# Expert queries' projection: a weight's high part times both operand parts in one 512-column matmul, sums added on VectorE

### Which function is being tuned?

```python
def peer_ffn(xn, wq, sub_keys, u_tab, v_tab):
    q = (xn @ wq).reshape(B, S, PEER_HEADS, 2, PEER_HALF)       # 256 x 2048 times 2048 x 2048
    s = jnp.einsum('bshpd,hpnd->bshpn', q, sub_keys)
    ...                                                          # top 16 of the pairs of each head -> experts, gates
    act = jax.nn.gelu(jnp.einsum('td,tkd->tk', xb, u_tab[eb]))   # gathered rows of u_tab, 128 for each token
    return jnp.einsum('tk,tkd->td', gb * act, v_tab[eb])
```

### What was edited?

The projection calls `multiply_twin` in place of `multiply`. For each quarter, 8 matmuls of 512 columns multiply the high part by both operand parts side by side, and 8 matmuls of 256 columns add the low part times the high operand; each half of a chunk has a bank of its own with two sums. ScalarE copies the first sum of each half (two copies in place of one), and VectorE adds the second one to it (`queries_added`) and frees the banks. VectorE adds chunk j behind its split of the last quarter of chunk j+1; the last chunk's addition stands behind the loop over the quarters, ahead of the rest of group 0's dot products. Two semaphores of the first norm become one, and lists of banks are named that nothing uses.

```diff
-    twin = [[bank[c + 4 * n].rearrange("p (s t) -> p s t", s=2) for n in range(2)] for c in range(2)]
+    def twin_of(*banks):
+        return [bank[n].rearrange("p (s t) -> p s t", s=2) for n in banks]
+
+    twin = [twin_of(0, 4), twin_of(1, 5)]
...
             wait(act, sem("peer_scored"), j - 1)
-            act.activation(qp[:, c], proj[c], ACT.Copy).then_inc(bank_free[c], 1)
+            for n in range(2):
+                ins = act.activation(qp[:, c, n], twin[c][n][:, 0], ACT.Copy)
+            ins.then_inc(sem("half_copied"), 1)
...
         for j in range(2 * 4):
-            multiply(pe, PQ + j // 2, j % 2, att_hi, att_lo, operand="h3" if j == 0 else None,
-                     behind={1 if j == 0 else 0: lambda j=j: behind_first(j)})
+            multiply_twin(pe, PQ + j // 2, j % 2, att_both, before=(lambda q: operand_ready(pe, "h3", q + 1)) if j == 0 else None,
+                          behind={1 if j == 0 else 0: lambda j=j: behind_first(j)})
...
+        def queries_added(j):
+
+            c = j % 2
+            dve.wait_ge(sem("half_copied"), 0 + 8 + j + 1)
+            for n in range(2):
+                ins = dve.tensor_tensor(qp[:, c, n], qp[:, c, n], twin[c][n][:, 1], ALU.add)
+            ins.then_inc(bank_free[c], 1)
+
         def peer_low(n):
 
             split_low(dve, PQ + n // 8, n // 4 % 2, (n % 4,))
+            if n % 4 == 3:
+                queries_added(n // 4 - 1)
...
         for n in range(17, 32):
             peer_low(n)
             if n % 5:
                 dot_row(0, done)
                 done += 1
+        queries_added(7)
         group(0, done)
```

More of the change, by code:

```diff
@@ L367, in hybrid_block @@
     proj = [bank[c].rearrange("p (n t) -> p n t", n=2) for c in range(2)]
-    twin = [[bank[c + 4 * n].rearrange("p (s t) -> p s t", s=2) for n in range(2)] for c in range(2)]
+    def twin_of(*banks):
+        return [bank[n].rearrange("p (s t) -> p s t", s=2) for n in banks]
+    twin = [twin_of(0, 4), twin_of(1, 5)]
+    twin_qk = [twin_of(0, 2), twin_of(1, 3)]
+    twin_r = [twin_of(0, 5), twin_of(1, 5)]
+    twin_xq = [twin_of(0, 3), twin_of(1, 5)]
     w_landed = [sem(f"w_landed{s}") for s in range(2 * UQ)]
@@ L456, in multiply, with multiply_twin @@
                 behind[q]()
-    def multiply_twin(pe, p, c, both, before=None, behind={}, freed=None):
+    def multiply_twin(pe, p, c, both, before=None, behind={}, freed=None, banks=twin, ahead={}):
         wait(pe, bank_free[c], p if freed is None else freed)
@@ L469, in multiply_twin @@
                 for n in range(2):
+                    if wide and q == 0 and n in ahead:
+                        ahead[n]()
                     cols = slice(n * P, (n + 1) * P)
@@ L477, in multiply_twin @@
                             pair = (w_lo[:, q, k, cols], both[:, 0, kt, :])
-                        mm = pe.matmul(twin[c][n] if wide else twin[c][n][:, 0], *pair, start=wide and first,
+                        mm = pe.matmul(banks[c][n] if wide else banks[c][n][:, 0], *pair, start=wide and first,
                                        stop=not wide and last, skip_group_check=True)
@@ L925, in _ @@
         copy_in(act, "x", hT, range(7))
-        act.wait_ge(sem("x_summed"), 1)
-        act.activation(stat[:, 0:2], gsum[:, 4:6], ACT.Sqrt, scale=1.0 / D, bias=const(EPSC)).then_inc(sem("x_root"), 1)
+        act.wait_ge(sem("x_rstd"), 1)
+        act.activation(stat[:, 0:2], gsum[:, 4:6], ACT.Sqrt, scale=1.0 / D, bias=const(EPSC)).then_inc(sem("x_rstd"), 1)
         copy_in(act, "x", hT, range(7, 8))
@@ L1935, in _ @@
         link(ins)
-        dve.tensor_reduce(gsum[:, 4:6], gsum[:, 0:4].rearrange("p (t n) -> p t n", t=TT), AX.X, ALU.add).then_inc(sem("x_summed"), 1)
-        dve.wait_ge(sem("x_root"), 1)
+        dve.tensor_reduce(gsum[:, 4:6], gsum[:, 0:4].rearrange("p (t n) -> p t n", t=TT), AX.X, ALU.add).then_inc(sem("x_rstd"), 1)
+        dve.wait_ge(sem("x_rstd"), 2)
         link(dve.reciprocal(stat[:, 2:4], stat[:, 0:2]))
@@ L2228, in halves_added @@
         def halves_added(done, c, out):
-            dve.wait_ge(sem("half_copied"), done)
+            dve.wait_ge(sem("half_copied"), 0 + done)
             for n in range(2):
```

### What does the profiler show before the change?

How to read it: one execution, slowest core, us unless ns; L and a number is a source line. 1 busy time by engine, 2 the same in 40 slices (tenths; PEclk the granted TensorE clock), 3 DMA queues, 4 the chain that set the end, 5 groups by cost and what they waited for, 6 DMA issues and landing times.

```text
span 2620.3 us, 35803 instructions
## 1 busy us (share of the span) xinstructions
PE 2313.2 (88%) x13097; PEld 2021.1 (77%) x13097; DVE 2027.9 (77%) x2622; ACT 1304.2 (50%) x2085; POOL 669.9 (26%) x339
## 2 busy tenths in 40 slices
PE   8999999999999999999999865456329999999997
PEld 7988889999988888889989765445227777777775
DVE  7786556667655745664467999989999999999999
ACT  4555544445544543444355324887645444444444
POOL 1000000000000000010001577878853343344431
PEclk9999999999999999999999987766659999999999
DMA  7444666554565555564457999999979999999997
GB/s 225 152 131 145 192 193 177 161 160 135 182 210 180 192 184 187 174 209 153 145 181 266 363 392 410 421 406 406 407 301 412 421 422 421 421 421 421 421 420 308
DMA packets 273975, 729.10 MB, mean 278 GB/s; under 512 B 21192, under 2 KB 164768, under 8 KB 215856
## 3 DMA queue, kind: packets, MB, share of 16 engines
q1 hardware_dynamic: 226432, 385.65, 42.8%
q0 software_dynamic: 46912, 340.81, 31.8%
q10 hardware_dynamic: 496, 0.84, 0.1%
HBM read 725.14 MB, written 2.10 MB: 278 GB/s over the span
## 4 chain that ended last, share of the span: by engine, by line
PE 60%; DMA 18%; DVE 15%; ACT 4%; issue 2%; POOL 2%; DVEq 0%; ACTq 0%; POOLq 0%
PE bank L429 20%; PE bank L451 18%; PE bank L478 10%; DVE b_u_ring L2368 7%; DMA b_v_raw<-in_peer_v 7%; DMA b_late_row<-in_peer_v,b_idx_all 4%; DMA b_late_row<-in_peer_u,b_idx_all 4%; PE bank L1824 3%; DMA b_u_ring<-in_peer_u,b_idx_all 2%; POOL b_u_ring L880 2%; PE bank L1836 2%; ACT b_distances L1280 2%; DVE b_late_row L2446 1%; PE bank L1613 1%; DVE b_hN L2453 1%
## 5 line engine op out<-in xcount | busy, mean ns | idle before, releaser
L415 DVE TENSOR_TENSOR b_w_both<-b_raw,b_w_both 128x1024 fp32r<-128x1024 f32 x464 | 564.5, 1235 | 421.5 <-ACT b_w_both L410 420.4
L410 ACT ACTIVATE b_w_both<-b_raw 128x1024 fp32r<-128x1024 f32 x464 | 483.7, 1057 | 539.6 <-PE bank L429 215.2
L880 POOL DMA_INDIRECT b_u_ring<-in_peer_u,b_idx_all x192 | 395.0, 2057 | 144.6 <-DVE b_dots L2368 53.6
L1824 PE MATMUL bank<-b_v_hi,b_e_parts 128*128 128x512 f32 x1536 | 385.0, 397 | 33.2 <-DVE b_e_parts L2434 20.1
L1364 ACT ACTIVATE b_v_hi<-b_v_raw 128x1024 fp32r<-128x1024 f32 x254 | 255.1, 1052 | 307.1 <-DVE b_v_lo L2429 155.5
L2368 DVE CUSTOM_DVE_ANT_0 b_u_ring<-b_u_ring,b_xnN 128x2048 f32<-128x2048 f32 x172 | 391.9, 2287 | 12.7 <-DMA b_u_ring<-in_peer_u,b_idx_all 12.7
L1824 PEld LDWEIGHTS bank<-b_v_hi,b_e_parts 128*128 128x128 f32 x1536 | 283.1, 188 | 123.1 <-issue 34.2
L429 PE MATMUL bank<-b_w_both,b_act_both 128*128 128x512 f32 x1536 | 353.7, 390 | 0.0
L429 PEld LDWEIGHTS bank<-b_w_both,b_act_both 128*128 128x128 f32 x1536 | 287.3, 188 | 59.3
L451 PE MATMUL bank<-b_act_both,b_w_both 128*128 128x256 f32 x2688 | 330.0, 284 | 0.0
L451 PEld LDWEIGHTS bank<-b_act_both,b_w_both 128*128 128x128 f32 x2688 | 325.3, 192 | 1.6 <-issue 1.3
(11 more groups left out here) (326 smaller groups left out, 2512.6 us busy)
## 6 DMA issues: line engine op xcount, KB each, us to landing
b_v_raw<-in_peer_v SPq DMA_DIRECT2D x128, 1024.0 KB, 11.6
b_raw<-in_w_in SPq DMA_DIRECT2D x208, 512.0 KB, 3.8
b_raw<-in_w_proj_dsa SPq DMA_DIRECT2D x32, 512.0 KB, 3.7
b_raw<-in_w_proj_gla SPq DMA_DIRECT2D x32, 512.0 KB, 4.1
b_raw<-in_w_xk SPq DMA_DIRECT2D x32, 512.0 KB, 3.5
b_raw<-in_w_out SPq DMA_DIRECT2D x32, 512.0 KB, 3.4
b_raw<-in_w_xv SPq DMA_DIRECT2D x32, 512.0 KB, 4.1
b_raw<-in_w_xq SPq DMA_DIRECT2D x32, 512.0 KB, 3.4
```

Source lines behind the costliest of these rows:

```text
L410: act.activation(w_hi[:, q], raw[:, UQ * c + q], ACT.Copy).then_inc(w_high, 1)
L415: dve.tensor_tensor(w_lo[:, q], raw[:, UQ * c + q], w_hi[:, q].bitcast(F32), ALU.subtract).then_inc(w_split, 1)
L880: pool.indirect_dma_start(u_ring[:, s], None, u_rows, bass.IndirectOffsetOnAxis(ap=idx_all[:, at:at + 1], axis=0)).then_inc(u_landed[s], 16)
L1824: mm = pe.matmul(value_bank(e is E_SHARED, v, m), e_parts[:, j // BATCH % 2, j % BATCH, e], v_hi[:, v_place(i), c:c + BANK], start=False, ...
```

### How fast was the old version?

| | |
|---|---|
| median of 3 runs | 2622.35 us (2617.98 to 2622.91) |
| profiled execution, its own time | 2622.0 us |
| its span | 2620.3 us |
| PE / DVE / ACT / POOL busy | 88% / 77% / 50% / 26% of the span |
| DMA | 729.10 MB, mean 278 GB/s |

### What was predicted before the run?

VectorE was taken to bound the projection and the dot products after it: 2 to 4 us at the stage's end, about 8 plus 0.8 at the last addition, 11 to 13 together; half absorbed, about +6, gives 2628.5 us (2620 to 2637).

### Faster or slower?

The kernel now needs 0.79% more time.

The changed kernel takes 2644.57 us (median; 2643.61 to 2646.32) against 2622.22 us for the kernel before: ratio 1.0079, 95% interval 1.0060 to 1.0098. It is slower by 22.3 us. The profiled execution has a span of 2644.6 us, 24.3 us more than before.

A forecast was written before the change was run, and what follows sets the result against it.

The forecast's parts named there:

- the two places where engines would wait: Projection: TensorE's sub-key products wait for additions, a microsecond or so a chunk; VectorE waits about 8 us for ScalarE's last copy.
- TensorE's gain: Projection: fewer matmuls with the same columns streamed give back 2.7 us at most over eight chunks.
- The additions' own work: VectorE pays 16 additions of 0.414 us, 6.6 us; seven chunks' worth, 5.8 us, lie inside the projection.
- The stage's end: End of the projection: 2 to 4 us later on VectorE, as TensorE falls to VectorE's pace.
- a stall of a microsecond or so a chunk: Projection: TensorE's sub-key products wait for an addition VectorE reaches only after the next chunk's last split.
- VectorE's idle time in the stage: Projection: VectorE idles 1.66 us in a 40 us window, about 4 us in the whole stage.
- VectorE's wait for the last chunk: After the last split: VectorE stands about 8 us for ScalarE's last copy, plus 0.8 us for the addition.
- Half of the delay absorbed later: After the projection: gathers land while VectorE stands, shortening 12.7 us of later waits; half absorbed, about +6 us left.
- strongest way to the other side: After the projection: gathers, not VectorE, set the pace, the stall is absorbed whole, TensorE's 2.7 us remain: 2619.5 us.

### Why was the prediction wrong: the waits were under-sized, and nothing was absorbed?

The forecast was slower, 2628.5 us with a range of 2620 to 2637; 2644.57 us was measured. The direction was right, and so were the two places where engines would wait; the size of the first wait and the share that would be absorbed were not.

**Main cause.** The change is 22.3 us slower because its additions on VectorE stand in places where other work waits for them, or where they wait themselves; the work is not the cause. The chunk's sub-key products, which TensorE does behind the first quarter of the next chunk, wait for an addition that VectorE reaches only behind the next chunk's last split; and the last chunk's addition stands ahead of dot products that were ready. With both moved (the sub-key products behind the third quarter, the last addition after the first group's dot products) and the same work, the kernel took 2624.19 us, 1.0001 of the kernel before (0.9992 to 1.0011). With as many additions of the same size that nobody waits for, the kernel before took 2625.26 us, against 2623.72 without them.

**TensorE's gain (predicted 2.7 us at most): right in size, worth nothing.** With the wide matmuls and no additions a chunk took 12.07 us instead of 12.40, but the time was 1.0002 of the kernel before (0.9991 to 1.0012). In its profile the lead was lost to a weight quarter that landed late: VectorE's last split began at 1471.62 us, against 1471.69 in the kernel before. With the additions in and both moves made, the chain of waits runs from 1417.1 us to the end of the stage through VectorE's own sequence of routing, splits, dot products and additions, and through no matmul.

**The additions' own work (6.6 us, of which gaps would take some): right.** 16 of them at 0.412 us; alone they moved the time by 1.5 us, not told apart from nothing (0.9991 to 1.0017).

**The stage's end, predicted 2 to 4 us later: the first step that failed.** It came 12.2 us later: the last split on VectorE began at 1483.88 us instead of 1471.69. The prediction gave TensorE a stall of a microsecond or so a chunk. That is what chunks 2 to 5 show (0.90 to 1.45 us), but chunk 1 waited 5.91 us, because its addition stands inside the routing of a head, behind a norm that waits for its gain. That could be read beforehand: in the kernel before, VectorE finished the split behind which this addition now stands at 1415.3 us, and TensorE had begun the products that now wait for it at 1411.18. The prediction also took VectorE's idle time in the stage as about 4 us, from one window of 40 us; from 1384 to 1484 us VectorE was busy 88.87 of 100, so 11.1 were idle, and room for the additions' work was not what was missing. The prediction took stalls on TensorE and gaps on VectorE as if one could fill the other. They feed each other: while TensorE waits, no quarter of the weight's buffer comes free, ScalarE splits nothing, and VectorE then waits for ScalarE (14.2 us in the stage instead of 8.8). The ring of addition, products, one quarter, ScalarE's split, three VectorE splits with two dot products and the next addition took 13.77 us, where matmuls alone had taken 12.40 a chunk. With the products moved behind the third quarter, which leaves TensorE two quarters to do before it needs the addition, its waits fell from 13.3 to 3.6 us, VectorE's from 14.2 to 3.2, and the time by 15.7 us to 2628.85.

**VectorE's wait for the last chunk, predicted about 8 us: right.** It was 8.12 us. With that addition alone put after the first group's dot products the kernel took 2635.85 us, 8.7 us less. A row of the trace shows what the wait held up: the dot product behind it began at 1496.76 us, right behind the addition, with no wait for its gathered row. The Trainium skill's page "PSUM — Partial Sum Buffer", section "Engine vs sequencer instructions", says that the queues of ScalarE, VectorE and GpSimd are strictly first in, first out; by that an instruction that waits holds all behind it, and the trace agrees: 8.12 us idle, with a ready dot product behind.

**Half of the delay absorbed later: the second step that failed.** All of it arrived. The delay was 21.7 us at the first dot product behind the stall (1475.05 to 1496.76), 24.1 at the start of the value stage, and the spans differ by 24.3. The idea was that gathers land while VectorE stands, so that it waits less for them later. Its wait for gathered rows from there to the value stage was 12.7 us before (1490 to 2010 us) and 12.0 after (1500 to 2040 us); its one wait for a product of TensorE in that stretch even grew, from 5.6 to 8.4 us. The gathers stood still too, as the next two views of the kernel after show: the DMA rate from 1480 to 1500 us in 40 slices of half a microsecond, and GpSimd's first issue of a gather after the stall (start us, us; in brackets the wait).

```profile
GB/s 459 360 262 197 180 360 442 410 311 295 66 229 475 393 442 246 0 0 0 147 147 180 360 393 459 328 82 0 0 0 0 0 0 0 0 0 0 0 0 0
```

```profile
1499.83 2.24 POOL L888 DMA_INDIRECT b_u_ring<-in_peer_u,b_idx_all  x1 [10.64 <-DVE b_dots L2378]
```

A gather needs a slot in the buffer of gathered rows, and a slot is freed by a dot product. VectorE's stall therefore stops the issue of gathers for 10.64 us, the transfers in flight run out, and from about 1493.5 us nothing moves; 181 GB/s on average in these 20 us, where the kernel before had 387. What VectorE lost, the gathers lost with it. That this is why nothing was absorbed is read from these rows; no run gave this buffer more slots.

**The forecast's strongest way to the other side**, that the gathers set the pace and absorb the stall whole, so that TensorE's 2.7 us remain, did not come for the same reason.

### What carries over to other kernels?

Before an addition is given to another engine, follow the ring that it closes: who waits for it, and does that engine's next step release what the addition stands behind? If so, the ring's length can become the new period (here 13.77 us instead of 12.40), and idle time on either engine is then no reserve. Put consumers where the producer surely has been (here two quarters later, worth 15.7 us), and put an instruction that must wait behind work that is ready (here 8.7 us). A stall can be absorbed downstream if the buffers between let the other side run ahead; here the stalled engine itself had to empty the buffer, and nothing was absorbed.

### What did the runs show of the hardware that was not expected?

After TensorE's wait of 5.91 us in the kernel after, the eight sub-key matmuls took 2.08 us, against 1.16 for every other chunk. The granted clock of the windows goes with it (the third column from the end):

```profile
1405.00:1411.00 6.00, 6.00 (x38) 5.33 (x37) 5.86 (x21) 2.79 (x4) 0.00 (x0) 1.00 0.30 99
...
1417.00:1420.00 3.00, 2.71 (x10) 2.54 (x11) 2.15 (x4) 0.58 (x2) 1.68 (x1) 0.50 0.54 175
1420.00:1425.00 5.00, 5.00 (x29) 4.37 (x28) 3.29 (x14) 3.73 (x7) 2.92 (x4) 0.98 0.93 357
```

It was at full speed (2.4 GHz) before the wait, at half (1.2 GHz) just behind it, and back at 0.98 in the next window. It made these products 0.9 us longer; how much of that reaches the end is not shown. The waits of 1.53 us and less left the products' time at 1.16 us. The kernel with both moves shows it again: the products that waited 6.94 us behind the last chunk took 2.08 us, at a granted clock of 0.50. The length of the wait alone does not decide it: with only the last addition moved, the last chunk's products waited 4.00 us and took 1.16 us; without additions, a chunk's products waited 2.58 us and took 1.92 us.
